# Two unused pads in the on-chip memory layout of a two-block transformer kernel: 48 to 16 words, and 32 to none

**Trace summary.** The page is one execution under the profiler, slowest core; times in us unless marked ns, Lnnn a source line. Parts: engine busy times, 40 slices in busy tenths (PEclk is TensorE's granted clock), DMA queues, the critical chain, the costliest instruction groups (busy, mean ns, idle before and its releaser), DMA issues.

```text
span 1327.7 us, 22440 instructions
## 1 busy us (share of the span) xinstructions
PE 1310.5 (99%) x8876; PEld 1186.1 (89%) x8876; DVE 869.6 (65%) x1140; ACT 721.1 (54%) x1070; POOL 49.6 (4%) x76
## 2 busy tenths in 40 slices
PE   8999999999999999999999999999999999999999
PEld 7998899999899779999989899889999888899997
DVE  6889878885898556555565675565555577655554
ACT  3676544444644556444466663655555667655554
POOL 0101000000111000000001000000000000000000
PEclk8899899999999999999999999999999999999999
DMA  9977789985799623555546544355655543455540
GB/s 353 368 283 266 263 284 320 321 304 194 248 355 352 209 68 127 191 190 190 191 157 212 173 134 134 127 184 191 192 191 191 186 160 100 132 192 190 190 158 33
DMA packets 147361, 275.54 MB, mean 208 GB/s; under 512 B 4727, under 2 KB 85391, under 8 KB 147160
## 3 DMA queue, kind: packets, MB, share of 16 engines
q1 hardware_dynamic: 132176, 220.21, 49.3%
q0 software_dynamic: 13872, 52.05, 11.5%
q10 hardware_dynamic: 1240, 2.26, 0.5%
HBM read 273.40 MB, written 1.10 MB: 207 GB/s over the span
## 4 chain that ended last, share of the span: by engine, by line
PE 91%; DVE 4%; ACT 2%; issue 1%; DMA 1%; ACTq 0%; DVEq 0%
PE ps L1986 89%; PE ps L2127 1%; DVE acc_a L1224 1%; DVE wlo L1211 1%; PE ps L2363 1%; ACT whi L514 1%; DMA voh<-in_voh 1%; DMA ada_ring<-in_ada_w 0%; ACT xn L568 0%; DVE x L1312 0%; DVE xn L1325 0%; DVE h L1304 0%; PE ps L2471 0%; DVE x L1319 0%; ACT small L575 0%
## 5 line engine op out<-in xcount | busy, mean ns | idle before, releaser
L1211 DVE TENSOR_TENSOR wlo<-raw,whi 128x1024 fp32r<-128x1024 f32 x400 | 484.7, 1223 | 343.0 <-ACT whi L514 342.7
L514 ACT CAST whi<-raw 128x1024 fp32r<-128x1024 f32 x400 | 418.7, 1053 | 462.0 <-PE ps L1986 450.6
L1986 PE MATMUL ps<-hhi,whi 128*128 128x256 f32 x1792 | 504.3, 281 | 2.5 <-DVE hlo L1372 2.0
L1986 PE MATMUL ps<-hlo,whi 128*128 128x256 f32 x1792 | 497.6, 278 | 0.0
L1986 PE MATMUL ps<-hhi,wlo 128*128 128x256 f32 x1792 | 497.4, 278 | 0.0
L1986 PEld LDWEIGHTS ps<-hhi,whi 128*128 128x128 f32 x1792 | 337.0, 188 | 9.5 <-issue 6.4
L1986 PEld LDWEIGHTS ps<-hlo,whi 128*128 128x128 f32 x1792 | 337.9, 189 | 4.4 <-issue 2.2
L1986 PEld LDWEIGHTS ps<-hhi,wlo 128*128 128x128 f32 x1792 | 336.7, 188 | 0.0
L1986 PE MATMUL ps<-whi,hidlo 128*128 128x512 f32 x432 | 170.2, 394 | 0.0
L1986 PE MATMUL ps<-wlo,hidhi 128*128 128x512 f32 x432 | 169.4, 392 | 0.0
L1986 PE MATMUL ps<-whi,hidhi 128*128 128x512 f32 x432 | 168.3, 390 | 0.0
(11 more groups left out here) (238 smaller groups left out, 1162.1 us busy)
## 6 DMA issues: line engine op xcount, KB each, us to landing
raw<-in_ffn_w_in SPq DMA_DIRECT2D x44, 1024.0 KB, 6.1
ada_ring<-in_ada_w POOLq DMA_DIRECT2D x40, 1024.0 KB, 7.5
raw<-in_w_mlp_up SPq DMA_DIRECT2D x32, 1024.0 KB, 5.4
raw<-in_w_mlp_down SPq DMA_DIRECT2D x32, 1024.0 KB, 5.0
raw<-in_ffn_w_out SPq DMA_DIRECT2D x22, 1024.0 KB, 5.0
raw<-in_att_w_qkv SPq DMA_DIRECT2D x18, 1024.0 KB, 6.0
raw<-in_w_in_even SPq DMA_DIRECT2D x18, 1024.0 KB, 5.1
raw<-in_hyb_w_in SPq DMA_DIRECT2D x10, 1024.0 KB, 11.0
```

Of the source, the lines that this page charges most:

```text
L514: A.copy(whi[:, H % 4, :], raw[:, slot(n), h * HALF:(h + 1) * HALF]).then_inc(s["hi_ready"], 1)
L1211: V.tensor_tensor(wlo[:, H % 4, :], raw[:, slot(n), h * HALF:(h + 1) * HALF], whi[:, H % 4, :].bitcast(F32), ALU.subtract).then_inc(s["lo_ ...
L1986: return pe.matmul(out, lhsT, rhs, start=first, stop=last, skip_group_check=True)
```

**Starting point.**

| what | value |
|---|---|
| median of three executions | 1329.45 us (1328.69 to 1332.44) |
| the profiled execution, its own time | 1329.45 us |
| its span in the profile | 1327.7 us |
| TensorE busy with matmuls (PE) | 1310.5 us, 99% |
| TensorE loading weights (PEld) | 1186.1 us, 89% |
| VectorE busy (DVE) | 869.6 us, 65% |
| ScalarE busy (ACT) | 721.1 us, 54% |
| mean granted clock of TensorE, as a share of full speed | 0.987 |

**Computes.**

```python
def first_block(x, c, ...):                      # DEPTH = 2
    for layer in range(DEPTH):
        # layer 0: pooling + gated linear recurrence; layer 1: dilated attention in three groups
        x = sandwich(x, modulation(c, ada_w[layer, 0], ada_b[layer, 0]), norm_pre[layer, 0], norm_post[layer, 0], mixer)
        x = sandwich(x, modulation(c, ada_w[layer, 1], ada_b[layer, 1]), norm_pre[layer, 1], norm_post[layer, 1], ffn)
    return x

def sandwich(x, mod, g_pre, g_post, fn):
    shift, scale, gate = mod
    h = rms_norm(x, g_pre) * (1.0 + scale[:, None]) + shift[:, None]
    return x + gate[:, None] * rms_norm(fn(h), g_post)

def second_block(x, ...):                        # DEPTH = 2
    for layer in range(DEPTH):
        h = rms_norm_2(x, norm_mix[layer])
        # layer 0: retention + window attention; layer 1: axial attention
        ...
        x = x + y
        h = rms_norm_2(x, norm_mlp[layer])
        x = x + jnp.square(jax.nn.relu(h @ w_mlp_up[layer])) @ w_mlp_down[layer]
    return x

def reference(x, c, ...):
    return second_block(first_block(x, c, ...), ...)
```

**Modification.** Two pads before and behind `x`, `hhi` and `hlo`.

```diff
         raw = sb(ctx, "raw", [P, RAW, 2 * HALF])
         whi = sb(ctx, "whi", [P, 4, HALF], F32R)
         wlo = sb(ctx, "wlo", [P, 4, HALF], F32R)
-        sb(ctx, "skew", [P, 48])
+        sb(ctx, "skew", [P, 16])
         x = sb(ctx, "x", [P, 2, D])
         hhi = sb(ctx, "hhi", [P, KD, S], F32R)
         hlo = sb(ctx, "hlo", [P, KD, S], F32R)
-        sb(ctx, "skew_end", [P, 32])
         cols = sb(ctx, "cols", [P, NCOLS])
```

**After the run.** The kernel now needs 1.0% more time.

| | before | with the change |
|---|---|---|
| median of four executions | 1329.07 us (1327.79 to 1332.44) | 1345.26 us (1345.02 to 1347.84) |
| ratio to before | 1 | 1.0105, 95% interval 1.0076 to 1.0136 |
| span of the profiled execution | 1327.7 us | 1340.2 us |
| mean granted clock of TensorE, share of full speed | 0.987 | 0.991 |

The change makes the kernel 16.2 us slower by the medians and 12.5 us by the two profiled spans. Three more executions with the change took 1338.77, 1340.51 and 1342.75 us; with them the means differ by 14.0 us, in line with the ratio. The granted clock isn't the reason: it is no lower than before.

What follows compares the result with a forecast made beforehand. The prediction took TensorE to bound the kernel almost everywhere; with no instruction, transfer or wait changed and no address costing anything, the changes summed to 0 us, giving about 1329.5 us, the time of before, in a range of 1325 to 1337 us.

Steps and rivals of the forecast that it cites:

- TensorE bounds the kernel: Whole kernel: TensorE busy 99% of the span, 91% of the chain that ended last; only its share of changes would show.
- no operand's address costs anything: 128x256 matmuls: 278 to 281 ns with hhi or hlo moving, 279 ns with whi, so addresses were taken to cost 0 us.
- The term put at 0 us: Whole kernel: the sum of changes in the speed of single TensorE instructions through their operands' addresses, forecast as 0 us.
- The slower end that was named: Matmuls with hhi or hlo moving: new distance to weight rings makes reads collide, to about 1356 us; chance of slower 0.19.
- price of 27 us: All 5376 matmuls with hhi or hlo moving: 118 ns each, 5 ns above the steady pace, would cost 27 us.

**Why the prediction was wrong.**

The forecast was no change, 1329.5 us in a range of 1325 to 1337; the kernel took 1345.26 us against 1329.07.

**What held.** TensorE bounds the kernel, and no instruction or wait changed: the change could act only through addresses, on TensorE's own pace. That is how it acted.

**The step that failed: that no operand's address costs anything, so that the sum of the changes is 0 us.** The prediction compared the mean lengths of 128x256 matmuls with the activations moving (278 to 281 ns) and with the weights moving (279 ns), found them alike, and took this for proof that the place of an operand is indifferent. It fails twice. The length of a pipelined matmul doesn't show its pace: with the change the mean length rose by 1 to 2 ns, from 281 to 283 in the largest group, while the steady time from start to start in the feed-forward phases rose from 113.3 to 117.8 ns. And what the change altered is the distance of the moving operand from the weights that are loaded meanwhile, which a comparison of one tensor with another can't show. The term put at 0 us measured 15.1 us.

**The main cause.** The change moves hhi and hlo, the activations that move through the 128x256 matmuls, 128 bytes towards the rings `whi` and `wlo` from which the weights are loaded, from the old distance to the new one. In the four feed-forward phases this takes the steady pace, from one matmul's start to the next, from 113 to 118 ns, and over all 5376 matmuls of this kind 15.1 us are lost, 13.3 of them in those phases. Moving x, hhi and hlo alone by 128 bytes gave 1343.1 us and 117.8 ns; moving only what lies behind them gave 1328.9 us; moving only the weight rings, with hhi in place, gave 1347.9 us and 117.9 ns; moving everything by 128 bytes, with all distances kept, gave 1327.9 us. In extra matmuls behind the end of the kernel, started and ordered as in an up projection and with VectorE and ScalarE idle, the pace at the old distance was 113.3 ns and at the new one 117.8; in another set of extra matmuls the pace repeated when the distance grew by 256 bytes.

**The slower end that was named.** The prediction did describe this loss: a new distance that makes reads collide, at the 118 ns that a few matmuls at the head of an up projection showed. It came true as far as the distance goes; that reads collide wasn't shown. It had a chance of 0.19. Its price of 27 us was too high, as it laid 5 ns on all 5376 matmuls: the two paces lie 4.5 ns apart, and about 1640 of the 5376 steps took 117 to 122 ns before already, 575 of them in the projection to queries, keys and values and 373 in the projections at the head of the second block. That the price used 118 ns is in part luck: the steps that it was read from are those in which a stretch settles, and they pass within the stretch. The warning stood elsewhere in the trace of before: the projection to queries, keys and values held 117.8 ns steadily, through 575 of its 576 matmuls, while the feed-forward phases ran the same shape at 113.

**What stays open.** The distance isn't the whole rule. At the old distance a stretch can run at 113.3 or at 117.8 ns: some extra matmuls behind a one-column matmul, or in another order of tiles, ran at 117.8 there, and with everything moved together the profiled execution ran the later two feed-forward phases at 118. Even one layout doesn't fix it: three traces of the unchanged layout have 178, 45 and 43 steps of 117 to 122 ns in the first feed-forward phase. At the new distance all extra groups started or ordered in the ways tried ran at 117.8, but the projection to queries, keys and values ran at 113 to 114 when only the rings or only x, hhi and hlo moved. So the runs show that the new distance made 118 ns the pace of all four feed-forward phases in each of the three kernels that have it; what picks the pace at a given distance they don't show. Why the distance counts is argued, not shown: weight loads of 187 to 189 ns run under matmuls that follow each other every 113 to 118 ns, so in a steady stretch two streams of reads overlap at all times (before the change, matmuls and weight loads were both busy for all of the 55 us from 355 to 410 us). The Trainium skill, "SBUF — State Buffer", section "Who interferes with whom", says that TensorE has two SBUF read ports, for the moving operand and for the weight load, independent of each other. So far as this would make the distance between the two operands indifferent, the trace disagrees, with 113.3 against 117.8 ns; at which point the two streams meet no run here shows. A kernel without weight loads under its matmuls wasn't tried.

**What to carry to other kernels.**

Where TensorE is busy all the time, read its pace from start to start, in each phase, and not from the mean length of a matmul: two paces for one shape in one trace mean that something unseen sets it. A pad, or a tensor declared earlier, can shift the moving operand against the weights, and here 128 bytes cost 1% of the whole kernel. So when a layout changes in a kernel bound by TensorE, measure again; keeping the distances between the operands of its matmuls kept the median time here, though not the pace of every phase.

**What the runs showed of the hardware that was not expected.**

- A stream of 128x256 matmuls, each with new weights, settles at a steady mean pace. In groups of 96 it was 113.3, 116.7, 117.3, 117.8, 118.3, 118.7 or 120.0 ns, depending in the main on the distance of the operands, tried in steps of 32 bytes and found to repeat after 256 bytes, and at some distances on more than that (113.3 or 117.8 ns at the distance before the change).
- It takes a few matmuls to settle: in extra matmuls at the old distance, started as in an up projection, the first steps were 117, 117, 120, 115, 115 ns, then 113 or 114 throughout.
- After a pause the pace can be another: in the trace of before, the first feed-forward phase opened with some 40 steady steps at 113 ns and, after a wait of TensorE, went on with 144 matmuls at 118.
- At 512 columns the distance counts as well: with the rings moved by 128 bytes against the hidden activations, the mean step of the down projections went from 229.4 to 233.6 ns.
